# Row units cut into quarters and set among the light units of a streaming encoder block

## The chip, the cores and the metric

The kernel runs on the 8 cores of one Trainium2 chip. Every core reads all the weights and computes 64 of the 512 tokens of the output; the cores exchange nothing. The metric is the device time in microseconds (us) of the slowest core. Below, TensorE is called PE, VectorE DVE, ScalarE ACT, GpSimd POOL and SyncE SP, as the profile does.

## The reference

One layer, all float32, 512 tokens, width 2048:

```python
h = rmsnorm(x, norm1)
proj = h @ w_in                                     # 2048 x 11336
u_pool, c_b, c_c, c_x, q, k, v, qi, ki, wi, gates = split(proj)
a = multiscale_pool(u_pool, pool_w, pool_scale)     # windows of 2, 4, 8, 16 tokens
b = c_b * causal_conv3(c_c * c_x, conv_w)
c = sparse_attention(rmsnorm(q), rmsnorm(k), v, qi, ki, wi, topk=128)   # 8 heads of 128
g = sigmoid(gates)
merged = g0 * (a @ w_pool_out) + g1 * (b @ w_conv_out) + g2 * (c @ w_attn_out)
x = x + merged @ w_o
x = x + square(relu(rmsnorm(x, norm2) @ w_ff1)) @ w_ff2      # 8192 wide
```

Keys and values are needed by every core for all 512 tokens, everything else only for the core's own 64 (and 16 before them).

## The kernel before

**The stream.** The weights are cut into 253 units, numbered 0 to 252, of 1 MB each (unit 0 is half of one). SP issues all their transfers, in one order (`LOADS`), each into a buffer of a ring. A light unit ("cols") holds weights that multiply the core's own 64 tokens; PE takes it as it landed, in 4 matmuls of 512 columns that the trace shows as 8 instructions, with a 128x64 stationary tile. A row unit ("rows") holds the 128 columns of one key or value head for all 512 tokens. It is multiplied in three terms: ACT copies a quarter of it rounded into `w_hi` (L928), DVE subtracts to get `w_lo` (L1141), and PE runs 4 tiles x 3 matmuls a quarter (L805 to L807), 48 for the unit, with a 128x128 stationary tile. There are four pairs of `w_hi` and `w_lo`.

**The order.** PE works the units in the order of `UNITS`. Row units 1 and 2 come first; the others are units 20, 30, 40, 49, 57, 65, 72, 79, 85, 90, 94, 98, 103 and 104, with 9, 9, 9, 8, 7, 7, 6, 6, 5, 4, 3, 3, 4 and 0 light units ahead of them (`SHARES`). Each row unit runs in one piece; 103 and 104 run together, quarter by quarter. Units from 105 on are light only: the rest of the attention projection, then the output projection, and from unit 125 the MLP. Small steps (transposes, scores, logits, softmax parts) hang behind given units in `PE_AFTER`, `ACT_AFTER` and `DVE_AFTER`; each engine runs its list in order. A row unit and most small steps use the five PSUM banks in turn (`TURN`).

**The ring.** Nine buffers (`RAWS`) serve the row stage. A light unit's buffer is free when PE has used it; a row unit's when its last quarter has been split. Three late buffers are free only when the last logits are masked (behind unit 95), one when unit 102 is used, one behind the third weighing, and four lie where the split activations were and come free with the quarters of units 103 and 104. `ring()` sorts the buffers by the unit that frees them, and SP waits for each load's buffer in that order, so one late buffer holds back every load behind it. In this table the load of unit 100 takes the buffer of 91, 101 that of 92, 102 that of 93, 103 that of 94 and 104 that of 95. Behind the last first use of the four buffers (unit 121 here) SP waits for all of unit 104, and issues the residual `x_res`, 512 KB:

```python
                if item == X_RES_BEHIND:
                    await_unit(sp, LAST_ROWS)
                    sp.dma_start(x_res[:], xres).then_inc(res_landed, 16)
```

**The head.** While the first rows run, DVE adds up the squares of all tokens (`all_add`, L1130 and L1135) and then those of the core's own (`own_sums`, L1090). PE needs both (L608 to L616) ahead of the first light unit, and the loads of units 10 and 11 need `own_sums`, as they take the place of its input.

Of the kernel before, what the change touches and what calls it, by code (L numbers as in the profile page):

```python
# [11 lines left out]
P = 128  # L12
CORES = 8
T = 64
# [99 lines left out]
def pieces(u):  # L114

    if UNITS[u][0] == "cols":
        return range(2)
    return range(1) if UNITS[u][1] == "ki" else range(4)


HEAD = 2
TOGETHER = (LAST_ROWS - 1, LAST_ROWS)
ORDER_OF_PIECES = [(1, 0), (1, 1), (1, 2), (0, 0), (1, 3)]
ORDER_OF_PIECES += [(u, c) for u in range(HEAD, TOGETHER[0]) for c in pieces(u)]
ORDER_OF_PIECES += [(u, c) for c in range(4) for u in TOGETHER]
ORDER_OF_PIECES += [(u, c) for u in range(LAST_ROWS + 1, NU) for c in pieces(u)]
USED = {piece: n + 1 for n, piece in enumerate(ORDER_OF_PIECES)}
SPLIT_PIECES = [(u, c) for u, c in ORDER_OF_PIECES if UNITS[u][0] == "rows" and UNITS[u][1] != "ki"]
SPLIT_NO = {piece: n for n, piece in enumerate(SPLIT_PIECES)}
# [23 lines left out]
def plan():  # L153
# [3 lines left out]
    def at(table, u, *names):  # L157
# [5 lines left out]
    at(dve, -1, ("ki_lo", 0), ("all_lo", 0), ("split_lo", 0), ("all_lo", 1), ("split_lo", 1), ("all_lo", 2),  # L163
       ("split_lo", 2), ("all_lo", 3), ("split_lo", 3), ("own_gain", 0), ("split_lo", 4), ("split_lo", 5),
       ("all_add", 1), ("split_lo", 6), ("split_lo", 7), ("gain", 0),
       ("all_add", 2), ("all_add", 3), ("own_sums", 0))
    early = 8
    at(act, HEAD, ("k_take", 0), ("ki_take", 0))
    k1 = ROW_AT["k", 1]
# [3 lines left out]

    when = HEAD
    for piece in range(early, len(SPLIT_PIECES)):
        when = max(when, SPLIT_PIECES[piece][0] - 2, SPLIT_PIECES[piece - PARTS][0])
        at(act, when, ("split_hi", piece))
        at(dve, when, ("split_lo", piece))

# [100 lines left out]


PE_AFTER, ACT_AFTER, DVE_AFTER = plan()
LOADS = [("unit", 0), ("x", 0), ("unit", 1), ("x", 1), ("x", 2), ("x", 3)] + [("unit", u) for u in range(2, NU)]
RAWS, LATE_RAWS, MORE_RAWS = 9, 5, 4
FIRST_MORE = RAWS + LATE_RAWS
X_DONE = (1.5, 1.6, 1.7, 1.8)
OWN_RAWS = (RAWS - 2, RAWS - 1)
KEYS_DONE = next(u for u, steps in PE_AFTER.items() if ("logits", PAIRS - 1) in steps) + 2
PAIR_2_DONE = next(u for u, steps in PE_AFTER.items() if ("weigh", 2) in steps)
LATE_FROM = (KEYS_DONE, KEYS_DONE, KEYS_DONE, LAST_OWN, PAIR_2_DONE)  # L290


def freed_behind(b):

    return (b - FIRST_MORE) // 2


def ring():

    free = [(2.3 if b in OWN_RAWS else -1.0, b) for b in range(RAWS)]  # L300
    free += [(LATE_FROM[i] + 0.1, RAWS + i) for i in range(LATE_RAWS)]
    free += [(LAST_ROWS - 0.7 + 0.25 * freed_behind(b), b) for b in range(FIRST_MORE, FIRST_MORE + MORE_RAWS)]
    held, count, out = {}, {}, []
    for kind, i in LOADS:
        free.sort()
        _, b = free.pop(0)
        out.append((b, count.get(b, 0), held.get(b)))
        count[b] = count.get(b, 0) + 1
        held[b] = (kind, i)
        free.append((X_DONE[i] if kind == "x" else float(i), b))  # L310
    return out


RING = {load: place for load, place in zip(LOADS, ring())}
X_RES_BEHIND = [load for load in LOADS if RING[load][0] >= FIRST_MORE and RING[load][1] == 0][-1]

ROW_STEPS = {u: [UNITS[u][1:]] for u in ROW_AT.values()}
ROW_STEPS.update({TOGETHER[0]: [UNITS[u][1:] for u in TOGETHER], TOGETHER[1]: []})
ORDER = [s for u in range(-1, NU) for s in ROW_STEPS.get(u, []) + PE_AFTER.get(u, [])]
SMALL = {s: n for n, s in enumerate(s for s in ORDER if s[0] not in ("ki", "k", "v"))}  # L320
TURN = {s: n for n, s in enumerate(ORDER)}
# [18 lines left out]
def build(nc, w, xT, xoT, xres, cst_dram, out):  # L340
# [3 lines left out]
    with ctx:  # L344
# [3 lines left out]
        def at(name, shape, dt, offset=None):  # L348
            size = 4
            for n in shape[1:]:  # L350
                size *= n
            if offset is None:
                offset, top[0] = top[0], top[0] + -(-size // 32) * 32
            return nc.alloc_sbuf_tensor_at(name, shape, dt, offset=base + offset)
# [57 lines left out]
        ss_junk = at("ss_junk", [P, S], F32, Z3 + 4 * KBY)  # L412

        r_row2 = at("r_row2", [P, S], F32)
        nat = at("nat", [P, S], F32)
        mask = at("mask", [P, S], F32)
        Z6 = top[0]
        qT = at("qT", [P, HEADS, T], F32)
        cst_late = at("cst_late", [P, C_N - C_LATE], F32)
        top[0] = Z6 + 8 * KBY  # L420

        Z7 = top[0]
        own = at("own", [P, KT, TH], F32)
        bT = at("bT", [P, 4, T], F32)
        aT = at("aT", [P, NW, T], F32)
        dT = at("dT", [P, NW, T], F32)
        raw += [at(f"raw{RAWS + i}", [P, 2, PIECE], F32, z) for i, z in enumerate((Z4, Z5, Z6, Z7, Z2 + 4 * KBY))]
        raw += under_split_x

# [59 lines left out]
        def await_small(eng, step):  # L489
            eng.wait_ge(small_made, SMALL[step] + 1)  # L490
# [7 lines left out]
        def await_unit(eng, u):  # L498
            eng.wait_ge(used, USED[u, pieces(u)[-1]])
# [42 lines left out]
        @block.sync  # L542
        def _(sp):
            def load(item):
                b, n, before = RING[item]
                if before is None:
                    if b >= FIRST_MORE:
                        sp.wait_ge(used, USED[LAST_ROWS, freed_behind(b)])
                    elif b == RAWS + 4:
                        await_small(sp, ("weigh", 2))  # L550
                    elif b == RAWS + 3:
                        await_unit(sp, LAST_OWN)
                    elif b >= RAWS:
                        sp.wait_ge(logit_ready, PAIRS)
                    elif b in OWN_RAWS:
                        sp.wait_ge(own_ready, 1)
                        sp.wait_ge(own_squared, 1)
                        sp.wait_ge(own_summed, 1)
                elif before[0] == "x":
                    sp.wait_ge(all_lo_done, 4 * before[1] + 4)  # L560
                    sp.wait_ge(all_squared, before[1] + 1)
                elif before[1] == 0:
                    sp.wait_ge(ki_lo_done, 1)
                elif UNITS[before[1]][0] == "rows":
                    sp.wait_ge(lo_done, SPLIT_NO[before[1], 3] + 1)
                else:
                    await_unit(sp, before[1])
                if item == ("unit", 0):
                    sp.dma_start(raw[b][:, 0, :], w[0][:, 0:PIECE]).then_inc(raw_landed[b], 16)
                elif item[0] == "x":  # L570
                    sp.dma_start(raw[b][:].rearrange("p s (k t) -> p (s k) t", t=S),
                                 xT[:, 4 * item[1]:4 * item[1] + 4]).then_inc(raw_landed[b], 16)
                elif item == ("unit", NU - 1):
                    sp.dma_start(raw[b][:, 0, :], w[NU - 1][:, 0:PIECE]).then_inc(raw_landed[b], 16)
                    sp.dma_start(raw[b][:, 1, :], w[NU - 1][:, PIECE:]).then_inc(last_half_landed, 16)
                else:
                    sp.dma_start(raw[b][:].rearrange("p s c -> p (s c)"), w[item[1]]).then_inc(raw_landed[b], 16)

            sp.dma_start(cst[:, 0:C_HEAD], cst_dram[:, 0:C_HEAD]).then_inc(head_landed, 16)
            for item in LOADS:  # L580
                load(item)
                if item == ("unit", 2):
                    sp.dma_start(h_own[:], xoT).then_inc(own_landed, 16)
                if item == ("unit", HEAD + 2):
                    sp.dma_start(cst[:, C_HEAD:], cst_dram[:, C_HEAD:C_LATE]).then_inc(cst_landed, 16)
                    sp.dma_start(cst_late[:], cst_dram[:, C_LATE:]).then_inc(cst_late_landed, 16)
# [4 lines that stand above are left out]
            for n in range(2):  # L591
                sp.wait_ge(y_ready, n + 1)
                sp.dma_start(out[n], y[n][:]).then_inc(out_written, 16)
            sp.wait_ge(out_written, 2 * 16)

        @block.tensor
        def _(pe):
# [209 lines left out]
                    mm = pe.matmul(o, wh, all_lo[:, k, :], start=False, stop=last)  # L807
                return mm

            def rows(u, kind, n):  # L810
                bank_for((kind, n))
                for c in range(4):
                    piece = SPLIT_NO[u, c]
                    pe.wait_ge(lo_done, piece + 1)
                    row_tiles((kind, n), piece, c).then_inc(used, 1)

            def rows_together():

                for u in TOGETHER:
                    bank_for(UNITS[u][1:])  # L820
                for c in range(4):
                    for u in TOGETHER:
                        piece = SPLIT_NO[u, c]
                        pe.wait_ge(lo_done, piece + 1)
                        row_tiles(UNITS[u][1:], piece, c).then_inc(used, 1)

            def ki_tiles(tiles):

# [20 lines left out]

            head_rows()  # L850
            for u, unit in enumerate(UNITS):
                if u < HEAD:
                    pass
                elif unit[0] == "cols":
                    columns(u, *unit[1:])
                elif u == TOGETHER[0]:
                    rows_together()
                elif u == TOGETHER[1]:
                    pass
                else:  # L860
                    rows(u, *unit[1:])
                for name, i in PE_AFTER.get(u, []):
                    steps[name](i)

# [613 lines left out]
```

## Time and profile before

| what | value |
|---|---|
| median of 2 runs | 839.88 us (839.8 and 839.96) |
| the profiled execution's own time | 836.14 us |
| its span, slowest core (core 5) | 834.1 us; the eight cores 827.9 to 834.1 |
| PE busy | 681.2 us, 82% |
| DVE, ACT, POOL busy | 147.7, 133.7 and 9.4 us |
| read from memory | 271.04 MB, 326 GB/s over the span |
| the chain that ended last | PE 51%, transfers 45% |

The profiled execution took 836.14 us, 2.0 us more than its span, and 3.7 us less than the median of the two runs.

### The profile page before, as it was taken

To read this page: it belongs to the slowest core of one execution; us is meant where nothing else is said; L and a number is where in the kernel's file an instruction comes from. 1 tells how busy PE (TensorE), PEld (TensorE's weight loads), DVE (VectorE), ACT (ScalarE), POOL (GpSimd) and SP (SyncE) were. 2 spreads that over 40 slices of the span, in tenths; PEclk is the share of its full clock that TensorE was granted. 3 is DMA by queue.
4 is the path that set the end of the run, shared out by engine and by line. 5 is a ranking of instruction groups with operands and counts; after the bars stand their busy time and mean duration, and the time that the engine had idled before them with its cause. 6 is when DMAs were issued, how large, how long until landed. Compare 5 with 4: busy or idle time off the path is not lost.

```text
span 834.1 us, 7298 instructions; the slowest of 8 cores (827.9 to 834.1 us)
## 1 busy us (share of the span) xinstructions
PE 681.2 (82%) x3116; PEld 300.9 (36%) x3116; DVE 147.7 (18%) x247; ACT 133.7 (16%) x217; POOL 9.4 (1%) x19
## 2 busy tenths in 40 slices
PE   3999999999999999999999766666666656665756
PEld 2843536365555556666533211111111111111111
DVE  3852637310114123222110000000000000000000
ACT  3832122221113352323100000000000000000000
POOL 0000002010000000000000000000000000000000
PEclk9999999999999999999999999999999999999999
DMA  8999999989999998889999999999999999999995
GB/s 233 316 343 339 341 333 344 341 292 326 342 346 339 328 331 283 278 264 339 332 345 337 338 339 340 341 342 340 341 340 341 340 336 343 339 341 337 340 343 191
DMA packets 38192, 272.05 MB, mean 326 GB/s; under 512 B 4240, under 2 KB 4496, under 8 KB 5520
## 3 DMA queue, kind: packets, MB, share of 16 engines
q1 hardware_dynamic: 38160, 271.58, 96.8%
q8 instruction: 25, 0.41, 0.2%
q14 instruction: 7, 0.06, 0.0%
HBM read 271.04 MB, written 0.52 MB: 326 GB/s over the span
## 4 chain that ended last, share of the span: by engine, by line
PE 51%; DMA 45%; DVE 1%; ACT 1%; issue 0%; SPq 0%; ACTq 0%; DVEq 0%
DMA raw<-w 44%; PE banks L786 25%; PE banks L805 7%; PE banks L806 7%; PE banks L807 7%; PE banks L769 1%; DMA raw<-xT 1%; PE banks L832 1%; PE banks L834 1%; DVE all_sq L1130 1%; PE banks L671 1%; PE banks L706 0%; PE banks L655 0%; PE banks L684 0%; PE banks L692 0%; PE banks L716 0%
## 5 line engine op out<-in xcount | busy, mean ns | idle before, releaser
L786 PE MATMUL banks<-raw,f_st 128*64 128x512 f32 x512 | 125.3, 611 | 71.7 <-DMA raw<-w 71.7
L786 PE MATMUL banks<-raw,h2T 128*64 128x512 f32 x512 | 122.2, 603 | 60.4 <-DMA raw<-w 60.4
L786 PE MATMUL banks<-raw,own 128*64 128x512 f32 x608 | 143.6, 605 | 0.2 <-ACT sig L964 0.2
L805 PE MATMUL banks<-all_hi,w_hi 128*128 128x512 f32 x256 | 101.7, 397 | 0.0
L806 PE MATMUL banks<-all_hi,w_lo 128*128 128x512 f32 x256 | 100.1, 391 | 0.0
L807 PE MATMUL banks<-all_lo,w_hi 128*128 128x512 f32 x256 | 99.9, 390 | 0.0
L786 PEld LDWEIGHTS banks<-raw,f_st 128*64 128x64 f32 x512 | 31.4, 137 | 164.2 <-DMA raw<-w 127.2
L786 PEld LDWEIGHTS banks<-raw,h2T 128*64 128x64 f32 x512 | 31.8, 136 | 145.3 <-DMA raw<-w 103.2
L786 PEld LDWEIGHTS banks<-raw,own 128*64 128x64 f32 x608 | 39.5, 138 | 75.2 <-issue 74.9
L1141 DVE TENSOR_TENSOR w_lo<-raw,w_hi 128x512 fp32r<-128x512 f32 x64 | 40.6, 687 | 93.3 <-ACT w_hi L928 93.2
L805 PEld LDWEIGHTS banks<-all_hi,w_hi 128*128 128x128 f32 x256 | 48.3, 189 | 18.7 <-issue 8.3
L807 PEld LDWEIGHTS banks<-all_lo,w_hi 128*128 128x128 f32 x256 | 48.2, 188 | 10.4
L806 PEld LDWEIGHTS banks<-all_hi,w_lo 128*128 128x128 f32 x256 | 48.3, 189 | 9.6
L928 ACT ACTIVATE w_hi<-raw 128x512 fp32r<-128x512 f32 x64 | 35.7, 620 | 21.0 <-PE banks L807 14.7
L1319 DVE TENSOR_REDUCE st<-banks 128x1 f32<-128x2 f32 x1 | 0.2, 159 | 194.1 <-PE banks L736 194.1
L1301 DVE SCALAR_TENSOR_TENSOR y<-banks,st,x 128x512 f32<-128x512 f32 x2 | 1.5, 750 | 185.7 <-PE banks L786 185.7
L786 PE MATMUL banks<-raw,mT 128*64 128x512 f32 x128 | 28.1, 594 | 0.0
L975 ACT ACTIVATE f_relu<-banks 128x512 f32<-128x512 f32 x8 | 4.8, 597 | 136.0 <-PE banks L786 136.0
L832 PE MATMUL banks<-all_hi,ki_w 128*128 128x512 f32 x16 | 7.3, 458 | 13.5 <-ACT all_hi L916 13.5
L1023 ACT ACTIVATE k_sq<-banks 128x512 f32<-128x512 f32 x8 | 4.8, 595 | 70.5 <-PE banks L807 69.8
L786 PEld LDWEIGHTS banks<-raw,mT 128*64 128x64 f32 x128 | 9.0, 137 | 17.5 <-issue 17.5
L1033 ACT ACTIVATE head<-banks 128x512 f32<-128x512 f32 x8 | 4.8, 598 | 61.8 <-PE banks L807 61.8
(182 smaller groups left out, 351.7 us busy)
## 6 DMA issues: line engine op xcount, KB each, us to landing
raw<-w SPq DMA_DIRECT2D x251, 1024.0 KB, 22.1
raw<-xT SPq DMA_DIRECT2D x4, 1024.0 KB, 16.3
raw<-w SPq DMA_DIRECT2D x3, 512.0 KB, 28.7
h_own<-xoT SPq DMA_DIRECT2D x1, 640.0 KB, 22.8
cst_late<-cst SPq DMA_DIRECT2D x1, 640.0 KB, 10.1
x_res<-xres SPq DMA_DIRECT2D x1, 512.0 KB, 15.6
out<-y SPq DMA_DIRECT2D x2, 256.0 KB, 14.3
cst<-cst SPq DMA_DIRECT2D x1, 168.0 KB, 8.1
```

What stands on the lines that cost most here:

```text
L671: pe.matmul(o, qz[:, 2 * j:2 * j + 2, :].rearrange("p h t -> p (h t)"), kiT[:], start=True, stop=True).then_inc(small_made, 1)
L769: mm = pe.matmul(o[QUAD * q:QUAD * q + QUAD, :], own[:, k, 0:QUAD], moving, start=i == 0, stop=i == (KH if name[1] == 0 else KH // 2) - 1)
L786: mm = pe.matmul(acc_bank(name)[T * half:T * half + T, :], stationary(name, k), raw_of(("unit", u))[:, s, S * half:S * half + S], start=i ...
L805: pe.matmul(o, wh, all_hi[:, k, :], start=first, stop=False)
L806: pe.matmul(o, wl, all_hi[:, k, :], start=False, stop=False)
L807: mm = pe.matmul(o, wh, all_lo[:, k, :], start=False, stop=last)
L832: pe.matmul(o, ki_w[:, k, :, :].rearrange("p e c -> p (e c)"), all_hi[:, k, :], start=k == 0, stop=False)
L834: mm = pe.matmul(o, ki_w[:, k, :, :].rearrange("p e c -> p (e c)"), all_lo[:, k, :], start=False, stop=k == KT - 1)
L928: act.activation(w_hi[piece % PARTS][:], quarter_of(u, c), ACT.Copy).then_inc(hi_done, 1)
L975: act.activation(f_relu[n % 2][:], acc_bank(g), ACT.Relu).then_inc(acc_sem(g), 1)
L1130: dve.tensor_tensor(all_sq[0][:], all_sq[0][:], all_sq[c if c < 3 else 1][:], ALU.add).then_inc(all_added, 1)
L1141: dve.tensor_tensor(w_lo[piece % PARTS][:], quarter_of(u, c), w_hi[piece % PARTS][:].bitcast(F32), ALU.subtract).then_inc(lo_done, 1)
```

## The change

Each row unit from 20 on is cut into its four quarters. With three light units or more in front of it, quarter 0 now stands ahead of the third light unit before it, quarter 1 ahead of the second, quarter 2 ahead of the first, and quarter 3 where the unit stood. For units 103 and 104 the quarters of both stand there. So the order around unit 94 was 91, 92, 93, 94 and is now: quarter 0 of 94, 91, quarter 1, 92, quarter 2, 93, quarter 3. The row unit's load and its splits move forward with it, and its bank is taken at quarter 0.

One of the three late buffers, the third, is free with the product of the pooling (a small step behind unit 42) and not with the last logits; for this some tiles change their places (`nat`, `dT`, `qT`). The ring, sorted anew, has ten buffers from then on: the load of unit 107 takes the buffer of 97, those of 108 and 109 the two late ones that are left, 110 that of 98, 117 that of 101. The four buffers of the split activations are first used by units 112, 113, 115 and 116, so `x_res` now stands behind unit 116.

`own_sums` stands ahead of the third and fourth `all_add` on DVE.

```diff
+def mixed():
+    out = {}
+    for r in sorted(ROW_AT.values()):
+        if r < HEAD or r == TOGETHER[1]:
+            continue
+        lights = 0
+        while lights < 3 and UNITS[r - lights - 1][0] == "cols":
+            lights += 1
+        rows = TOGETHER if r == TOGETHER[0] else (r,)
+        for c in range(4):
+            out.setdefault(r - max(0, min(lights, 3 - c)), []).extend((u, c) for u in rows)
+    return out
+
+QUARTERS = mixed()
-ORDER_OF_PIECES += [(u, c) for u in range(HEAD, TOGETHER[0]) for c in pieces(u)]
-ORDER_OF_PIECES += [(u, c) for c in range(4) for u in TOGETHER]
-ORDER_OF_PIECES += [(u, c) for u in range(LAST_ROWS + 1, NU) for c in pieces(u)]
+ORDER_OF_PIECES += [piece for u in range(HEAD, NU) for piece in
+                    QUARTERS.get(u, []) + ([(u, c) for c in range(2)] if UNITS[u][0] == "cols" else [])]
+RUN_AT = {piece: u for u, quarters in QUARTERS.items() for piece in quarters} | {(1, c): 1 for c in range(4)}
...
-       ("all_add", 2), ("all_add", 3), ("own_sums", 0))
+       ("own_sums", 0), ("all_add", 2), ("all_add", 3))
...
-        when = max(when, SPLIT_PIECES[piece][0] - 2, SPLIT_PIECES[piece - PARTS][0])
+        when = max(when, RUN_AT[SPLIT_PIECES[piece]] - 2, RUN_AT[SPLIT_PIECES[piece - PARTS]])
...
+LOADS += [("unit", u) for u in dict.fromkeys(u for u, _ in ORDER_OF_PIECES) if u >= HEAD]
...
-LATE_FROM = (KEYS_DONE, KEYS_DONE, KEYS_DONE, LAST_OWN, PAIR_2_DONE)
+POOLED = next(u for u, steps in PE_AFTER.items() if ("pool_mm", 0) in steps)
+LATE_FROM = (KEYS_DONE, KEYS_DONE, POOLED, LAST_OWN, PAIR_2_DONE)
...
+                    elif b == RAWS + 2:
+                        await_small(sp, ("pool_mm", 0))
                     elif b >= RAWS:
                         sp.wait_ge(logit_ready, PAIRS)
...
+            def row_quarter(u, c):
+                step, piece = UNITS[u][1:], SPLIT_NO[u, c]
+                if c == 0:
+                    bank_for(step)
+                pe.wait_ge(lo_done, piece + 1)
+                row_tiles(step, piece, c).then_inc(used, 1)
...
             for u, unit in enumerate(UNITS):
+                for quarter in QUARTERS.get(u, []):
+                    row_quarter(*quarter)
+                if unit[0] == "cols":
                     columns(u, *unit[1:])
                 for name, i in PE_AFTER.get(u, []):
                     steps[name](i)
```

## Rows read from the trace of the kernel before

**Rows 1.** The page, 40 equal slices of the span: PE and DMA shares.

```profile
PE   3999999999999999999999766666666656665756
...
DMA  8999999989999998889999999999999999999995
```

**Rows 2.** Stretches: PE, PEld, DVE, ACT, POOL busy; PE clock, DMA share, GB/s.

```profile
50.00:60.00 10.00, 10.00 (x72) 3.97 (x70) 3.75 (x9) 5.25 (x8) 0.00 (x0) 0.85 1.01 344
...
320.00:330.00 10.00, 10.00 (x47) 4.37 (x46) 3.79 (x6) 3.78 (x7) 0.00 (x0) 1.00 0.72 233
340.00:350.00 10.00, 10.00 (x47) 5.69 (x44) 5.95 (x9) 5.96 (x8) 0.00 (x0) 1.00 0.77 244
354.00:358.00 4.00, 4.00 (x19) 2.11 (x20) 0.78 (x2) 1.93 (x4) 0.00 (x0) 1.00 0.58 217
358.00:362.00 4.00, 4.00 (x22) 1.43 (x20) 3.82 (x7) 0.83 (x3) 0.00 (x0) 1.00 0.41 143
```

**Rows 3.** The page, costliest groups: busy, mean ns of one, idle before and releaser.

```profile
L786 PE MATMUL banks<-raw,own 128*64 128x512 f32 x608 | 143.6, 605 | 0.2 <-ACT sig L964 0.2
L805 PE MATMUL banks<-all_hi,w_hi 128*128 128x512 f32 x256 | 101.7, 397 | 0.0
L1141 DVE TENSOR_TENSOR w_lo<-raw,w_hi 128x512 fp32r<-128x512 f32 x64 | 40.6, 687 | 93.3 <-ACT w_hi L928 93.2
```

**Rows 4.** The waits of SP's queue, 305 to 400 us: total, count, longest.

```profile
SPq L577 <- PE banks L786: 67.0, 16, 12.2
```

**Rows 5.** Timeline of SP's queue: start us, us, what; loads of units 104 to 110.

```profile
357.94 7.80 SPq L577 DMA_DIRECT2D raw<-w  x7
```

**Rows 6.** The chain that ended last, late row stage: start, us, what.

```profile
327.65 0.43 PE banks L805
...
338.75 3.58 PE banks L786 x16
...
344.91 0.43 PE banks L805
...
356.03 1.87 PE banks L786 x8
...
361.06 1.87 PE banks L786 x8
...
404.91 0.24 PE banks L807
```

**Rows 7.** The same chain: seven light units, row unit 65, light units.

```profile
228.11 12.17 PE banks L786 x56
240.28 0.43 PE banks L805
...
251.43 3.58 PE banks L786 x16
...
302.78 5.15 PE banks L786 x24
```

**Rows 8.** Timeline of PE inside row unit 85: 5th and 48th matmul.

```profile
309.75 0.39 PE L806 MATMUL banks<-all_hi,w_lo 128*128 128x512 f32 x1
...
319.51 0.39 PE L807 MATMUL banks<-all_lo,w_hi 128*128 128x512 f32 x1
```

**Rows 9.** Timeline of SP's queue: the residual's load.

```profile
405.17 0.33 SPq L589 DMA_DIRECT2D x_res<-xres  x1
```

**Rows 10.** The chain that ended last: the last transfer.

```profile
795.64 31.54 DMA raw<-w
```

**Rows 11.** Timelines of ACT, DVE and PE around the first sums.

```profile
35.54 1.26 ACT L897 ACTIVATE own_sq<-h_own 128x1280 f32<-128x1280 f32 x1
...
38.64 4.69 DVE L1130 TENSOR_TENSOR all_sq<-all_sq,all_sq 128x2048 f32<-128x2048 f32 x2 [1.45 <-ACT all_sq L921]
...
45.23 2.29 DVE L1090 TENSOR_REDUCE ms_sum<-own_sq 128x80 f32<-128x1280 f32 x1
...
47.67 0.28 PE L608 MATMUL banks<-ones,ms_sum 128*64 128x1 f32 x4 [1.88 <-DVE ms_sum L1090]
```

More of the change, by code:

```diff
@@ L282 @@
 PE_AFTER, ACT_AFTER, DVE_AFTER = plan()
-LOADS = [("unit", 0), ("x", 0), ("unit", 1), ("x", 1), ("x", 2), ("x", 3)] + [("unit", u) for u in range(2, NU)]
+LOADS = [("unit", 0), ("x", 0), ("unit", 1), ("x", 1), ("x", 2), ("x", 3)]
+LOADS += [("unit", u) for u in dict.fromkeys(u for u, _ in ORDER_OF_PIECES) if u >= HEAD]
 RAWS, LATE_RAWS, MORE_RAWS = 9, 5, 4
 FIRST_MORE = RAWS + LATE_RAWS
-X_DONE = (1.5, 1.6, 1.7, 1.8)
 OWN_RAWS = (RAWS - 2, RAWS - 1)
@@ L298, in ring @@
 def ring():
-    free = [(2.3 if b in OWN_RAWS else -1.0, b) for b in range(RAWS)]
-    free += [(LATE_FROM[i] + 0.1, RAWS + i) for i in range(LATE_RAWS)]
-    free += [(LAST_ROWS - 0.7 + 0.25 * freed_behind(b), b) for b in range(FIRST_MORE, FIRST_MORE + MORE_RAWS)]
+    done = {u: USED[u, pieces(u)[-1]] for u in range(NU)}
+    free = [(done[2] + 0.3 if b in OWN_RAWS else -1.0, b) for b in range(RAWS)]
+    free += [(done[LATE_FROM[i]] + 0.1, RAWS + i) for i in range(LATE_RAWS)]
+    free += [(USED[LAST_ROWS, freed_behind(b)] + 0.1, b) for b in range(FIRST_MORE, FIRST_MORE + MORE_RAWS)]
     held, count, out = {}, {}, []
@@ L309, in ring @@
         held[b] = (kind, i)
-        free.append((X_DONE[i] if kind == "x" else float(i), b))
+        free.append((done[1] + 0.1 * i if kind == "x" else done[i], b))
     return out
@@ L315 @@
 X_RES_BEHIND = [load for load in LOADS if RING[load][0] >= FIRST_MORE and RING[load][1] == 0][-1]
-ROW_STEPS = {u: [UNITS[u][1:]] for u in ROW_AT.values()}
-ROW_STEPS.update({TOGETHER[0]: [UNITS[u][1:] for u in TOGETHER], TOGETHER[1]: []})
+ROW_STEPS = {u: [UNITS[u][1:]] for u in range(HEAD)}
+ROW_STEPS.update({u: [UNITS[r][1:] for r, c in quarters if c == 0] for u, quarters in QUARTERS.items()})
 ORDER = [s for u in range(-1, NU) for s in ROW_STEPS.get(u, []) + PE_AFTER.get(u, [])]
@@ L414, in build @@
         r_row2 = at("r_row2", [P, S], F32)
+        mask = at("mask", [P, S], F32)
+        qT = at("qT", [P, HEADS, T], F32)
+        Z6 = top[0]
         nat = at("nat", [P, S], F32)
-        mask = at("mask", [P, S], F32)
-        Z6 = top[0]
-        qT = at("qT", [P, HEADS, T], F32)
         cst_late = at("cst_late", [P, C_N - C_LATE], F32)
-        top[0] = Z6 + 8 * KBY
+        dT = at("dT", [P, NW, T], F32)
         Z7 = top[0]
@@ L425, in build @@
         aT = at("aT", [P, NW, T], F32)
-        dT = at("dT", [P, NW, T], F32)
+        top[0] = Z7 + 8 * KBY
         raw += [at(f"raw{RAWS + i}", [P, 2, PIECE], F32, z) for i, z in enumerate((Z4, Z5, Z6, Z7, Z2 + 4 * KBY))]
@@ L808, in row_tiles @@
                 return mm
[L810 to L825, printed above, removed]
+            def row_quarter(u, c):
[4 more added lines that the diff above has]
+                row_tiles(step, piece, c).then_inc(used, 1)
             def ki_tiles(tiles):
@@ L851, in _ @@
             for u, unit in enumerate(UNITS):
-                if u < HEAD:
-                    pass
-                elif unit[0] == "cols":
+                for quarter in QUARTERS.get(u, []):
+                    row_quarter(*quarter)
+                if unit[0] == "cols":
                     columns(u, *unit[1:])
[L856 to L861, printed above, removed]
                 for name, i in PE_AFTER.get(u, []):
```

## The prediction

> **What bounds the kernel now.** I read the page's shares over time first. From the 23rd slice to the last but one, PE is busy five to seven tenths and the transfers nine or more: that half waits for weights. In slices 2 to 22 PE is full, the transfers at eight or nine tenths [rows 1]. So the end is set by when the transfers are done, and the time that can be won or lost is the time in which the queue of transfers stands still. I looked for that next, by stretches: the DMA share is below 1 at 320 to 330, 340 to 350, 354 to 358 and 358 to 362 us. The missing parts are 2.8, 2.3, 1.7 and 2.4 us, together 9.2 us [rows 2].
>
> Why does it stop there? In the row stage PE waits for next to nothing: 0.2 us ahead of all the light units' matmuls there, 0.0 ahead of the row tiles [rows 3]. So PE sets the pace, and SP waits for PE to free buffers: 67 us in 16 waits between 305 and 400, the longest 12.2 [rows 4]. That one ends at 357.94, when unit 95 is done and the load of unit 104 can go [rows 5]. At that moment eight of the nine buffers hold units 96 to 103. They have landed, for the queue has been running dry since 354 [rows 2]. The ring is simply full. From 357.94 on the transfers run with little pause until 827.18 [rows 10], and carry units 104 to 252 and the half-size residual: 149.5 MB in 469.2 us, **3.14 us a unit**.
>
> PE needs more than that here: from the start of unit 90 to that of 94, four units in 17.3 us (344.91 - 327.65), from there to the end of unit 97's work, again four, 18.0 (361.06 + 1.87 - 344.91) [rows 6], against 4 x 3.14 = 12.6 for the transfers. While the ring is full, the queue must stand about 5 us in each such group, in whatever order its parts run.
>
> From this follows the rule for the sum: **the time moves with the last stop of the queue**. A load that is k places further on in the queue than unit 104 may go 3.14 x k later than 357.94 at no cost; beyond that each microsecond counts once.
>
> **The change part by part.**
>
> *More switches on PE.* Inside a row unit a matmul starts every 0.227 us ((319.51 - 309.75) / 43) [rows 8], so 48 take 10.90. A light unit among its like takes 8 x 0.2146 = 1.72 (5.15 for 24) [rows 7]. Seven light units and row unit 65 should then take 12.02 + 10.90 = 22.92; they take 12.17 + 11.15 = 23.32 [rows 7]. The **0.40 us** is the price of one pair of switches, from light to row and back. It hides behind nothing, as PE is the engine that is late. The change makes a row unit into four pieces. Of the 14 row units, 103 and 104 stay together, so there were 13 pieces; now 13 x 4 = 52, less two, as the last quarter of 90 meets the first of 94, and that of 94 the first of 98. That is 50, 37 pairs more: 37 x 0.40 = **14.8 us** until the end of unit 104. The change shows no light unit alone between two quarters in the trace of before, so bounds: 0.20, what a row unit alone shows above 10.90 (338.75 - 327.65 = 11.10 [rows 6]), and 0.47, if the excess at each edge stacks up: the first row matmul 0.43 in place of 0.23 [rows 7], its last 0.1, a light unit 1.87 in place of 1.72 [rows 6]. I take 0.40, as it is measured over a whole pair; the ends give 7.4 and 17.4 us.
>
> The Trainium skill, TensorEngine Tiling, Key Properties, says that a change of the tiling mode drains TensorE; light units run 128x64 tiles and row units 128x128. The Trainium skill, TensorE: Matmul & The Clock Gate, Single matmul latency, puts the constant part of a lone warm matmul at 166 ns; with that as the price of a drain, an estimate from that page, 74 switches would be 12.3 us, and the time 2.5 us below my forecast.
>
> *Light units freed later.* Three quarters now stand ahead of a group's third light unit. For unit 97, which frees the buffer of unit 107, these are 3 x 12 x 0.227 = 8.2 us that came behind it before. Its load is three places behind that of 104. 34 of the new pairs lie ahead of it, 13.6 us.
>
> *The tenth buffer* is worth one place, 3.14 us, and is in that count: before, the buffer of 97 went to unit 106, now to 107. *The moved tiles* cost nothing; no engine's access changes.
>
> *Own sums sooner.* The squares are ready at 36.80 (35.54 + 1.26), the sums run only at 45.23, and PE idles 1.88 us for them [rows 11]. Put ahead of the two additions, they run from 36.80 to 39.1, and the additions, which began at 38.64 and ended where the sums began, move back by some 0.5, to 45.7. PE is done with its row at 45.79 (47.67 - 1.88) and goes straight on: **-1.9 us**. In the stretch behind, the granted clock is 0.85 on average [rows 2], so for a part of it at the lower of its two levels, 1.2 GHz, behind that idle time; without it the clock may not fall: 0 to 1.5 us (10 x 0.15) more, and I take 1.0. The loads of units 10 and 11 go sooner, but the queue stands still nowhere there, so this gives nothing. All in all -2.9.
>
> *The splits* are two light units ahead of their quarters as before, at 0.69 us for a DVE part [rows 3]; while PE works the two light units and the quarters between them they are covered. If the cover went, each quarter would wait.
>
> *The residual's place.* This is what is late next. SP issues `x_res` behind all of unit 104, and it now stands behind the load of unit 116, not 121. Unit 104 ended at 405.15 (404.91 + 0.24) [rows 6] and the residual went at 405.17 [rows 9]; now 405.17 + 14.8 - 2.9 = **417.1**. Queued behind that wait are the loads of unit 117 and all later ones, although buffers for them are free. Unit 117 is 13 places behind unit 104, which buys 13 x 3.14 = 40.8 us. The sum: 417.1 - 357.94 - 40.8 = **+18.4 us**.
>
> For comparison, unit 107: 361.06 + 1.87 + 8.2 + 13.6 - 2.9 = 381.8, three places: 381.8 - 357.94 - 9.4 = +14.5. It comes first and is the smaller, so the residual's wait decides, and the last stop of the queue is there.
>
> Against the profiled execution: 836.14 + 18.4 = 854.5. The median of the runs lies 3.7 higher, and I carry that over: **858.3 us**. With the bounds of the switch (7.4 and 17.4): 850.9 to 860.9.
>
> **The rivals.**
>
> *Even releases win.* In the row stage SP's waits of up to 12.2 us turn into waits of about 4.8 (a quarter, a light unit, a pair of switches). If the stops come from bursts, that is, if the queue runs dry only because buffers come free three at a time, then all 9.2 us vanish: 839.9 - 9.2 = 830.7, faster. It would be decided by whether the ring is full when the queue stops. For it speaks that each stop falls into a row unit; against it the full ring at 357.94, and 17.3 us of PE for 12.6 of transfers, which no order alters. The Trainium skill, Perfetto Trace Analysis, Optimization Strategy, says that interleaving regimes with different contended engines may improve a kernel; this rival is that rule, and the pace of these rows does not bear it out. Chance 0.10.
>
> *Switches are free between quarters*, as the weight load could run ahead in short pieces. Then unit 107 costs 361.06 + 1.87 + 8.2 - 2.9 - 357.94 - 9.4 = +0.9, and the residual 405.17 - 2.9 - 357.94 - 40.8 = +3.5: 843.4. Against it: the 0.40 shows in every group that I worked out. Chance 0.12.
>
> *The splits come late.* In-order lists on ACT and DVE now have single splits between softmax and scale steps. If each of the 40 quarters from row unit 57 on waited for one DVE part, 0.69 us [rows 3], PE would be 27.6 us later, and the time up to 886. Against it: two light units and a quarter or two, over 6 us, lie between split and use. Chance 0.08.
>
> **How the numbers follow.** Forecast 858.3, chance 0.70, itself 850.9 to 860.9. The range takes in the free switches below and a few late splits above: 843 to 863; the even releases (0.10) and most of the late splits (0.08) are left out. Two per cent, about what a measurement of this kernel can tell from no change, is 16.8 us: 823.1 or 856.7. Slower than that: two thirds of the forecast's 0.70, and the late splits, 0.08, 0.55 in all. Faster than that: 0.01, as even the even releases give only 9.2. Within it: 0.44.
>
> **What would show it.** In the profile after: PE without the 1.88 us ahead of the first sums; four row pieces a unit, with light units of about 1.9 between them, and the end of unit 104 near 417; SP's longest wait near the residual some 16 us; the DMA share well below 1 all through 320 to 420 and 1 from there on; the stretch from the residual's load to the last transfer as long as 136.5 x 3.14 = 429 us. I am wrong if unit 104 ends before 410 (the switches are cheaper), if the queue stands still less than before, or if PE shows waits for `w_lo`.

## The result, and the profile after

The kernel after takes 852.26 us, the median of nine runs (850.38 to 853.33); the kernel before took 836.75 in eight (834.59 to 839.96). The ratio is **1.0176 [1.0157, 1.0196]**, about 14.7 us more. The forecast was 858.3 us, 18.4 us more than before, with a range of 843 to 863. The profiled execution after took 850.75 us with a span of 849.0, against 834.1 before: 14.9 us more. All lines below are of core 0, the slowest.

First the page's shares of PE and of the transfers, in 40 equal slices of the span, to be held against [rows 1].

```profile
PE   3999999999999999999999666666666656666566
...
DMA  9999999999999997679899999999999999999995
```

The second half looks as it did, transfer-bound to the end. What is new is a deeper dent: slices 16 to 18, some 318 to 382 us, have the transfers at seven, six and seven tenths, where the kernel before had eight in each, with PE full beside them. The next view cuts that into stretches; its columns are those of [rows 2], with the DMA share last but one and GB/s last.

```profile
50.00:60.00 10.00, 10.00 (x84) 4.07 (x82) 4.43 (x10) 4.32 (x8) 0.00 (x0) 1.00 0.99 338
...
320.00:330.00 10.00, 10.00 (x46) 5.36 (x42) 4.72 (x8) 5.40 (x9) 0.00 (x0) 1.00 0.84 279
330.00:340.00 10.00, 10.00 (x45) 5.70 (x44) 2.77 (x4) 1.75 (x3) 0.00 (x0) 1.00 0.77 247
340.00:350.00 10.00, 10.00 (x43) 5.85 (x43) 2.08 (x3) 4.24 (x6) 0.00 (x0) 1.00 0.73 260
350.00:360.00 10.00, 10.00 (x44) 5.16 (x42) 1.26 (x2) 3.67 (x5) 0.00 (x0) 1.00 0.61 211
360.00:370.00 10.00, 10.00 (x45) 6.47 (x44) 5.43 (x9) 1.12 (x2) 0.00 (x0) 1.00 0.80 238
370.00:380.00 10.00, 10.00 (x45) 5.68 (x44) 4.06 (x8) 2.48 (x5) 0.00 (x0) 1.00 0.53 185
380.00:390.00 10.00, 10.00 (x45) 6.54 (x45) 1.38 (x2) 2.54 (x5) 0.00 (x0) 1.00 0.99 317
390.00:400.00 10.00, 10.00 (x47) 6.16 (x44) 2.68 (x4) 2.86 (x4) 0.00 (x0) 1.00 0.99 305
400.00:410.00 10.00, 10.00 (x57) 7.10 (x56) 0.00 (x0) 1.06 (x2) 0.00 (x0) 1.00 1.02 358
410.00:420.00 10.00, 8.34 (x54) 5.52 (x54) 1.38 (x2) 2.12 (x5) 0.00 (x0) 1.00 0.75 228
```

From 320 to 380, each stretch times what its share lacks of 1 gives 1.6, 2.3, 2.7, 3.9, 2.0 and 4.7 and, around the residual, 2.5 us: 19.7 us in which the queue stands, where [rows 2] gave 9.2. That is 10.5 of the 14.9 us. The rest lies earlier: from 280 to 320 us the four stretches of 10 us move 301, 299, 292 and 291 GB/s, with shares of 0.94 and more, where those of the kernel before moved 328, 345, 324 and 333. That is 1.47 MB less, 1.4 units or some 4.4 us. From 380 to 410 the share is back at 1, which the prediction had not: it expected a share well below 1 all through 320 to 420. PE's column reads 10.00 in all the stretches from 320 to 380: it is never short of work there, only slower.

Now the waits of SP's queue from 305 to 420 us (total, count, longest), which answer to [rows 4].

```profile
SPq L600 <- PE banks L809: 75.6, 18, 6.8
SPq L612 <- PE banks L830: 15.1, 1, 15.1
SPq L600 <- PE banks L830: 11.1, 2, 5.7
```

The same waits of the kernel before, over the same stretch:

```profile
SPq L577 <- PE banks L786: 78.2, 21, 12.2
SPq L577 <- DVE w_lo L1141: 10.3, 2, 9.2
SPq L589 <- PE banks L807: 9.2, 1, 9.2
```

The longest wait for a light unit fell from 12.2 to 6.8 us, so the releases are indeed more even, and the total of all waits is no smaller: 101.8 us against 97.7. The second line of the kernel after is the residual's wait behind unit 104, 15.1 us long; some 16 were forecast.

Two starts of SP's timeline answer to [rows 5] and [rows 9]: the load of unit 107, the first of ten, and the residual.

```profile
378.63 19.89 SPq L600 DMA_DIRECT2D raw<-w  x10
413.59 0.33 SPq L612 DMA_DIRECT2D x_res<-xres  x1
```

Last, the chain that ended last (start, us, what). It shows two light units among quarters, a quarter behind a small step, the end of unit 104 and the last transfer; [rows 6], [rows 7] and [rows 10] are its counterparts.

```profile
331.93 0.59 PE banks L722 x4
332.51 0.23 PE banks L828
...
335.28 1.87 PE banks L809 x8
337.15 0.43 PE banks L828
...
340.13 1.87 PE banks L809 x8
342.00 0.43 PE banks L828
...
413.33 0.25 PE banks L830
...
809.48 32.33 DMA raw<-w
```

The ledger of the prediction closes with these numbers. The residual went at 413.59 and the next load stands 13 places behind that of unit 104: 413.59 - 357.94 - 13 x 3.14 = +14.9 us, which is the difference of the spans. From the residual to the last transfer's end at 841.81 are 428.2 us, forecast 429. Unit 107 by the same rule: 378.63 - 357.94 - 9.4 = +11.3, the smaller of the two.

### The profile page after: what moved, and what is told of

Read it like the earlier page. It is cut to its first block, busy times and chain, and to the rows that moved or that the text cites. A ratio compares the mean times of both kernels' runs of the same rounds, so it can differ in the third digit from the quotient of the medians.

```text
span 849.0 us, 7302 instructions; the slowest of 8 cores (842.6 to 849.0 us)
## 1 busy us (share of the span) xinstructions
PE 691.7 (81%) x3116; PEld 293.5 (35%) x3116; DVE 149.4 (18%) x247; ACT 134.1 (16%) x217; POOL 9.4 (1%) x19
## 4 chain that ended last, share of the span: by engine, by line
PE 50%; DMA 48%; DVE 1%; ACT 1%; SPq 0%; issue 0%; ACTq 0%
DMA raw<-w 47%; PE banks L809 23%; PE banks L828 8%; PE banks L829 7%; PE banks L830 7%; DMA raw<-xT 2%; PE banks L792 1%; PE banks L694 0%; PE banks L729 0%; PE banks L707 0%; PE banks L715 0%; PE banks L739 0%; DVE all_lo L1130 0%; PE banks L678 0%; PE banks L722 0%; PE banks L847 0%
## 5 line engine op out<-in xcount | busy, mean ns | idle before, releaser
L809 PE MATMUL banks<-raw,own 128*64 128x512 f32 x608 | 145.8, 603 | 0.2 <-ACT sig L971 0.2
L828 PE MATMUL banks<-all_hi,w_hi 128*128 128x512 f32 x256 | 106.5, 416 | 0.1
L1148 DVE TENSOR_TENSOR w_lo<-raw,w_hi 128x512 fp32r<-128x512 f32 x64 | 43.1, 690 | 138.2 <-ACT w_hi L935 137.7
L809 PEld LDWEIGHTS banks<-raw,own 128*64 128x64 f32 x608 | 37.2, 136 | 69.1 <-issue 68.9
L935 ACT ACTIVATE w_hi<-raw 128x512 fp32r<-128x512 f32 x64 | 37.8, 623 | 50.7 <-PE banks L830 29.9
L809 PE MATMUL banks<-raw,cT 128*64 128x512 f32 x64 | 15.1, 602 | 0.0
## 6 DMA issues: line engine op xcount, KB each, us to landing
out<-y SPq DMA_DIRECT2D x2, 256.0 KB, 14.7
```

What stands on the lines that cost most here:

```text
L809: mm = pe.matmul(acc_bank(name)[T * half:T * half + T, :], stationary(name, k), raw_of(("unit", u))[:, s, S * half:S * half + S], start=i ...
L828: pe.matmul(o, wh, all_hi[:, k, :], start=first, stop=False)
L935: act.activation(w_hi[piece % PARTS][:], quarter_of(u, c), ACT.Copy).then_inc(hi_done, 1)
L1148: dve.tensor_tensor(w_lo[piece % PARTS][:], quarter_of(u, c), w_hi[piece % PARTS][:].bitcast(F32), ALU.subtract).then_inc(lo_done, 1)
```

## The experiments

My theory was the prediction's: the time moves with the last stop of the queue, the switches between light and row tiles on PE cost most, then come the late light units and the residual's wait. The rivals were uneven releases as the cause of the stops, switches at no cost, and late splits. The eight kernels below were run in two sessions, on two chips, with the kernel before at 843.62 us in one (e1 to e4) and 835.82 in the other (e6 to e9). So only ratios to the kernel before on the same chip are compared, and the microseconds given with them are the ratio's share of that time. The kernel before was not profiled in these sessions, so that the ledgers take its 357.94 from the first profile. Pairs of switches are counted here as in the prediction; the section behind this one counts them in the trace.

### The residual's load, six places later

The kernel after, with one line changed:

```diff
-X_RES_BEHIND = [load for load in LOADS if RING[load][0] >= FIRST_MORE and RING[load][1] == 0][-1]
+X_RES_BEHIND = ("unit", LAST_ROWS + 18)
```

> The changed kernel, with the residual issued behind the load of unit 122 in place of 116; nothing else differs. Theory (the time moves with the last stop of the queue, and that is now the residual's wait): the last stop becomes the load of unit 107, 378.6 us in the changed kernel, three places behind 357.94: 378.6 - 357.94 - 9.4 = +11.3 us against the kernel before, that is 3.5 us less than the changed kernel's +14.9, about 848; SP's wait of 15.1 us ahead of the residual holds back no load. Rival (the extra switches on PE count as such, wherever SP waits): the same as the changed kernel, 852.

Measured: 1.0143 [1.0115, 1.0171], +12.1 us (9.7 to 14.4). The two starts on SP's timeline, of unit 107 and of the residual, and the residual's wait:

```profile
380.20 0.33 SPq L600 DMA_DIRECT2D raw<-w  x1
...
415.16 0.33 SPq L612 DMA_DIRECT2D x_res<-xres  x1
```

```profile
SPq L612 <- PE banks L830: 3.9, 1, 3.9
```

The residual's wait shrinks from 15.1 to 3.9 us, and it now stands 19 places behind unit 104, so that it costs nothing: 415.16 - 357.94 - 59.7 is below zero. Unit 107 decides instead: 380.20 - 357.94 - 9.4 = +12.9, in a profiled execution 5.2 us longer than the median. The trace agrees with the theory, and most of the loss is there without the residual. The times alone do not tell the theory from its rival, by which the loss would stay at 14.7: they differ by 2.6 us, while the two intervals overlap.

### Whole row units ahead of the three light units

In the kernel after, all four quarters stand ahead of the third light unit. The light units come free later still, three at a time, and there are no more switches than before.

```diff
-            out.setdefault(r - max(0, min(lights, 3 - c)), []).extend((u, c) for u in rows)
+            out.setdefault(r - lights, []).extend((u, c) for u in rows)
```

> The changed kernel, but all four quarters of each row unit stand in one piece ahead of the three light units: the rows are as early as in the change, and there are no more switches than before. Theory (switches): unit 104 ends near 401, 13 us sooner than in the changed kernel; the loads of units 106 and 107 then come at +0.4 and -0.2 us against the kernel before, so the time is that of before within 1 us, 836 to 838. Rival (light units freed later are the cost, not the switches): every light unit is freed even later here than in the changed kernel, so 852 or more.

Measured: 1.0057 [1.0036, 1.0079], +4.8 us. That is some 10 us less than the kernel after, with light units freed later and in coarser lumps. So lateness and unevenness don't explain those 10 us; what the kernel after has and this one lacks is the pairs of switches, 37 by the prediction's count. The lines are unit 106's load, the last stop, and the residual.

```profile
368.07 0.33 SPq L600 DMA_DIRECT2D raw<-w  x1
...
397.57 0.33 SPq L612 DMA_DIRECT2D x_res<-xres  x1
```

The ledger: 368.07 - 357.94 - 2 x 3.14 = +3.9, and for the residual, 12 places behind, 397.57 - 357.94 - 37.7 = +2.0. The loss is larger than the 1 us that I expected, in part because moving a whole unit brings waits into PE that the kernel after has not; this is from PE's waits, 90 to 450 us:

```profile
PE banks L729 <- ACT head L1040: 1.0, 1, 1.0
...
PE banks L722 <- DVE prob_b L1269: 0.6, 1, 0.6
PE banks L739 <- issue: 0.6, 1, 0.6
```

### Halves in place of quarters

Two quarters ahead of the second light unit, two where the unit stood: 13 pairs more than before, not 37.

```diff
+            out.setdefault(r - (min(lights, 2) if c < 2 else 0), []).extend((u, c) for u in rows)
```

> The changed kernel, but row units are cut into halves: quarters 0 and 1 ahead of the second light unit before, 2 and 3 where the unit stood. 13 pairs of switches more than before and not 37. Theory (a fixed price of 0.35 us a pair): unit 104 ends at 405.2 - 4.4 + 4.5 = 405.3, the residual stands behind unit 116 as in the change: 405.3 - 357.94 - 40.8 = +6.5 us, about 843. Rival (no price per switch; the order alone costs): like the changed kernel, 852, or like the kernel before, 837.

Measured: 1.0089 [1.0063, 1.0115], +7.5 us (5.3 to 9.7). It lies between whole units and quarters, where the count of pairs puts it, but the pairs are not all of it. In the profiled execution, 1.2 us longer than the median, the residual went at 409.10, a ledger of +10.4, with one wait on PE that was not foreseen and, behind it, a lower granted clock:

```profile
PE banks L700 <- DVE score L1198: 2.6, 1, 2.6
```

```profile
80.00:90.00 10.00, 7.38 (x32) 2.37 (x31) 3.47 (x6) 2.67 (x5) 0.00 (x0) 0.97 1.00 347
90.00:100.00 10.00, 10.00 (x44) 5.90 (x44) 9.44 (x20) 0.00 (x0) 0.00 (x0) 0.86 1.00 341
```

The missing shares are worth 1.7 us. The score step stands behind two splits of row unit 20 in DVE's list, and these wait for the unit's transfer, which lands at 85.69.

### No quarters: the tenth buffer and the own sums together

```diff
+            out.setdefault(r, []).extend((u, c) for u in rows)
```

> The changed kernel with the row units in one piece where they stood before: what is left of the change are the tenth buffer and the sooner own sums. Theory (ring full, time moves with the last stop): PE 4.4 us sooner by the sums and the clock behind them, the load of unit 105 waits for unit 95 as that of 104 did, so one place, 3.1 us, more: 353.5 - 357.94 - 3.14 = -7.6 us, 829. Rival (the kernel is bound by its transfers and neither part shortens one): no change, 837.

Measured: 0.995 [0.9934, 0.9967], -4.2 us (-5.6 to -2.8). The expected -7.6 was missed; the other value, no change, is refuted as well. The tenth buffer is there: unit 105's load goes at 357.97, one place behind unit 104 and at the same time, -3.1 by the ledger. What is missing on the profiled core is the head start of the own sums. At the end of row unit 30 it is gone (138.56 us, against 138.53 before; ends of row units are taken as the start of the matmul behind them). The chain shows where, and beside it stand ACT's timeline, the waits of PE from 90 to 140 us and the stretch in which the longer one lies.

```profile
105.62 14.19 DMA raw<-w
119.81 2.13 issue
121.94 0.04 ACT w_hi L935
```

```profile
121.94 2.19 ACT L935 ACTIVATE w_hi<-raw 128x512 fp32r<-128x512 f32 x4 [2.14 <-issue]
124.04 1.39 ACT L949 ACTIVATE evac<-banks,st 128x512 f32<-128x512 f32 x2
```

```profile
PE banks L656 <- ACT evac L949: 1.9, 1, 1.9
PE banks L828 <- DVE w_lo L1148: 0.7, 1, 0.7
```

```profile
120.00:130.00 10.00, 8.05 (x35) 4.72 (x32) 6.49 (x16) 6.52 (x10) 0.00 (x0) 0.83 1.00 321
```

ACT works its list in order. The splits of row unit 30 wait there for the unit's transfer, issued at 105.62 and landed 16.2 us later, at 121.87 (the chain books the 2.13 us since ACT's last work as issue), and the evictions (L949) queued behind them come late for PE. The issue was 3.6 us sooner than before, the landing was not (121.96 before): an earlier PE meets a transfer that is no earlier. The wait for the evictions is 1.9 us, and behind it the granted clock is 0.83 for 10 us, worth 1.7. Together they are the 3.6 us that row unit 20 had been ahead (it ended at 102.63, before at 106.19); the 0.7 lies ahead of that end. All eight cores wait there, 0.7 to 2.0 us, and on two of them the clock falls, so the others keep a part of the lead.

### The own sums alone, and the tenth buffer alone

The first is the kernel before with the diff's line of DVE; the second is the kernel after with whole row units in their old place and `own_sums` last again.

```diff
-       ("all_add", 2), ("all_add", 3), ("own_sums", 0))
+       ("own_sums", 0), ("all_add", 2), ("all_add", 3))
```

> The kernel before, with the own sums ahead of the third and fourth addition and nothing else changed. First theory (PE is 4.4 us sooner from the first light unit on, by 2.1 us of idle time and the clock behind it, and keeps that to the last stop of the queue): -4.4 us. Second theory, formed on the run without quarters (ACT's split of row unit 30 waits for that unit's transfer, which lands near 121 us, and holds back the halo's eviction behind it; PE gives the lead back there): 0 us within 1, row unit 30 ends near 138.5 as before.

> The changed kernel with the row units in one piece where they stood before and the own sums late as before: the tenth buffer alone. Theory (the ring is full when the queue stops): one place in the queue, -3.1 us. Rival (the stops come from bursts, so one buffer more changes little): 0. Together with the run of the own sums alone it must give the -4.2 us of the run without quarters, if the parts add up.

Measured: 0.9973 [0.996, 0.9985] for the own sums, -2.3 us (-3.3 to -1.3), and 0.9971 [0.9956, 0.9987] for the tenth buffer, -2.4 us (-3.7 to -1.1). The buffer's 3.14 us lie within its interval and no effect is refuted. The own sums came out between the two values expected of them, and neither theory is borne out. The lead is not lost at row unit 30 here: on the profiled core that unit ended at 136.40, 2.1 us sooner than before, and row unit 20 at 104.05, also 2.1 sooner. Row unit 30's transfer landed at 117.9 to 121.2 on the eight cores, against 120.9 to 123.2 in the run without quarters, and PE waited at most 1.1 us there. On the profiled core the lead was small from the start, because the sums, put first, push the additions back, and PE waits for those:

```profile
PE banks L616 <- DVE all_sq L1135: 1.5, 1, 1.5
```

Together the two runs are -4.7, and the run with both gave -4.2: within their intervals they add up.

The second profile holds a finding on the clock. PE idles 1.88 us for the sums there, just as before [rows 11]; this is PE's timeline on core 2, whose profile it is:

```profile
47.56 0.28 PE L631 MATMUL banks<-ones,ms_sum 128*64 128x1 f32 x4 [1.88 <-DVE ms_sum L1097]
```

and these are the stretches from 50 to 60 us, as in [rows 2], of its cores 2 and 5:

```profile
50.00:60.00 10.00, 10.00 (x84) 4.09 (x82) 3.79 (x10) 5.14 (x8) 0.00 (x0) 1.00 1.00 348
...
50.00:60.00 10.00, 10.00 (x74) 3.99 (x72) 3.74 (x9) 5.26 (x8) 0.00 (x0) 0.86 1.00 348
```

Read over all cores from 40 to 60 us, the granted clock falls, for a part of the time to the lower of its two levels (1.2 and 2.4 GHz), in nine of sixteen (four of the kernel before, five here) and stays at 1.00 in the other seven, with the same idle time. Where it falls, the missing shares are worth 1.7 or 1.8 us each time: 0.91 and 0.92 on core 0 here are 0.9 + 0.8, 0.98 and 0.85 on core 5 before 0.2 + 1.5. In the eight kernels in which the own sums come sooner, all 64 cores show 1.00 from 40 to 60, also the three on which PE waits 0.9 to 1.5 us for the additions. So the 1.88 us bring the lower clock on about half of the cores, and the lead of the own sums is worth 1.9 us on some and 3.6 on others, less what the additions take back.

### Two row units only, ahead of their light units

Where the lead of the own sums is lost at row unit 30, that unit and unit 20 could run ahead of their three light units, and all the others stay where they were: no pair of switches more, and the small steps between get time.

```diff
+            out.setdefault(r - (lights if r in (20, 30) else 0), []).extend((u, c) for u in rows)
```

> The changed kernel, but only row units 20 and 30 stand ahead of three light units, each in one piece; all other row units are in one piece where they stood before. No more switches than before. Second theory (the own sums' lead is lost at row unit 30 because its transfer comes too late): with its load three places sooner the lead holds, row units 40 and later end 4 us sooner than before, and the time is 4.4 + 3.1 = 7.5 us below the kernel before. If the lead is lost for another reason: -3 to -4 as without quarters.

Measured: 0.9931 [0.9914, 0.9949], -5.8 us (-7.2 to -4.3), faster than both kernels and the lowest ratio of the study. Both values expected of it, -7.5 and -3 to -4, lie outside the interval. Row unit 40 ends at 171.15 us, against 174.71 before, so the lead is kept, 3.6 us and not the 4.4 expected. That the earlier place of the two units is what keeps it is not shown: the own sums alone kept their lead on this chip too, and the intervals of this run and of the run without quarters overlap. The last stop is unit 105's load, one place behind:

```profile
354.35 0.33 SPq L600 DMA_DIRECT2D raw<-w  x1
...
401.58 0.33 SPq L612 DMA_DIRECT2D x_res<-xres  x1
```

354.35 - 357.94 - 3.14 = -6.7 by the ledger. The same two units in quarters, six pairs of switches more:

```diff
+            out.setdefault(r - (max(0, min(lights, 3 - c)) if r in (20, 30) else 0), []).extend((u, c) for u in rows)
```

> As the run before this one, but row units 20 and 30 in quarters among their three light units, as the change has them. 6 pairs of switches more: theory, 6 x 0.35 = 2.1 us later at the end of unit 104 and in the time, so -5.4 us against the kernel before. Rival (switches cost nothing by themselves): -7.5 as with whole rows.

Measured: 0.9938 [0.9918, 0.9959], -5.2 us. The intervals overlap, so the time doesn't tell the two apart. In the profiles unit 105's load goes at 354.88, 0.5 us later than in whole units. That is the direction of six pairs, not their size of 2 us, and the traces show why. The profiled core here is done with row unit 2 at 44.79 us, the other at 45.69, a start 0.9 us sooner that no pair has to do with. From there to the end of unit 104 PE needs 1.4 us more in quarters, for four pairs by the trace's count and not six.

All kernels together test the rule of the last stop. The middle column is from each one's profile: start of the deciding load, less 357.94, less 3.14 a place.

| kernel | deciding load, places behind unit 104 | by the rule | by the ratio |
|---|---|---|---|
| after | behind the residual, 13 | +14.9 | +14.7 |
| residual later | unit 107, 3 | +12.9 | +12.1 |
| halves | behind the residual, 13 | +10.4 | +7.5 |
| whole units ahead | unit 106, 2 | +3.9 | +4.8 |
| own sums alone | unit 104, 0 | -2.1 | -2.3 |
| tenth buffer alone | unit 105, 1 | -4.5 | -2.4 |
| no quarters | unit 105, 1 | -3.1 | -4.2 |
| two row units in quarters | unit 105, 1 | -6.2 | -5.2 |
| two row units ahead | unit 105, 1 | -6.7 | -5.8 |

One execution stands against many here, and the two columns agree within 3 us, most within 1.1, over a span of 21. The rule leaves out how fast the stream behind the last stop runs, as the ratio does: from the deciding load to the last transfer a unit takes 3.19 to 3.22 us in the profiles of the first session and 3.13 to 3.15 in those of the second. The profiled core before lost 1.7 us to the clock and that of the tenth buffer nothing: against a core before that lost nothing, the rule would give -2.8 for it, near the -2.4.

## Why the prediction was right, and where it was off

**The rule was right.** PE paces the row stage, the ring is full, and the time moves with the last stop: the table above shows it in nine kernels. The steps that it named were found: the residual behind unit 116 decides, its wait is 15.1 us (some 16 forecast), the stretch behind it 428.2 us (429), and unit 107 comes second.

**The switches were mis-sized, by their count.** The term was 37 pairs x 0.40 = 14.8 us. From the end of row unit 20 to that of 104 PE needed 298.79 us before (404.98 - 106.19) and 310.47 after (413.40 - 102.93), 11.7 us more, with no wait of PE over 0.4 us and the granted clock at 1.00 in both. By the prediction's count 34 pairs lie in between, at 0.34. PE's timeline has fewer. There the tiles change to 128x128 from smaller ones 23 times before and 53 times after, 30 pairs more, and 11.7 / 30 = 0.39. So the price of 0.40 was right, and the count was too high.

What I left out is that small steps with 128x128 tiles stand among the light units. Before, such a step had light units on both sides. In the chain after, one of them (331.93) is followed by a quarter, whose first matmul takes 0.23 and not 0.43: step and quarter share a switch. A bare pair costs the price: from 335.28 to 340.13 in the chain after, a light unit and a quarter take 4.85 us, and without a switch they should take 1.72 + 12 x 0.227 = 4.44, so 0.41. (The upper bound of the price, 0.47, is 0.45 by the terms given for it.)

The count orders the other kernels too. The table has the profiled cores from the end of row unit 2 to that of 104, PE's waits and what the clock cost taken off; all five do the same work there.

| kernel | changes to 128x128 | PE's time, us |
|---|---|---|
| before | 32 | 355.2 |
| two row units ahead | 33 | 355.3 |
| two row units in quarters | 37 | 356.8 |
| halves | 42 | 358.7 |
| after | 64 | 367.8 |

So the change added 32 pairs, not 37, and some 12.5 us.

The rule drawn on for a second price, in the Trainium skill, TensorEngine Tiling (Array Packing), Key Properties, has a change of mode drain TensorE. The 0.43 at a change and the 0.23 where none takes place agree with that. The estimate that hung on the Trainium skill, TensorE: Matmul & The Clock Gate, Single matmul latency, 12.3 us for 74 switches, lay nearer to the 12.5 measured than my 14.8, but by luck: with the 64 switches of 32 pairs it would have been 10.6.

**The head was under-sized.** The term was -2.9 us: -1.9 of idle time and -1.0 of clock. The idle time is gone, as forecast: the step is at 45.58 in the timeline after, directly behind its row.

```profile
45.26 0.39 PE L830 MATMUL banks<-all_lo,w_hi 128*128 128x512 f32 x1
45.58 0.28 PE L631 MATMUL banks<-ones,ms_sum 128*64 128x1 f32 x4
```

Row unit 20 ended 3.3 us sooner (102.93 against 106.19) in spite of two pairs more by the trace, so the head gave some 4.0 us with 0.39 a pair. The granted clock makes up 1.7 of it, 0.2 and 1.5 in the stretches from 40 to 60: I had read the second stretch alone, and taken 1.0 of its 1.5. That the clock stays up without the idle time was right, and the experiments bear it out on all 64 cores. The row ahead of the step ended 0.1 us sooner (45.65 against 45.79), and the remaining 0.3 us is not settled. This holds for the profiled core before, one of those whose clock fell; over all runs and cores the own sums gave 2.3 us by themselves. The two terms together, -2.3 and -1.1, are 3.4 of the 3.5 us between the 18.4 forecast and the ledger's 14.9.

**The forecast's base.** Most of the rest of the miss (858.3 against 852.26) is not the change's: I added the change to the median of two runs, 839.88, and over eight runs the kernel before has 836.75, near the profiled execution's 836.14.

**Late light units.** Unit 107 was forecast at 381.8 and went at 378.63. Of its miss of 3.2 us the same two terms are 3.0, 1.9 for the pairs (30 by the trace and not 34 lie ahead of it) and 1.1 for the head, so that the 8.2 us of three quarters stand within 0.2. What lateness costs without switches, the run with whole units ahead bounds: it loses 4.8 us, 1.9 of them in the waits that it brought along, while the buffer and the own sums give back 4.2 as in the run without quarters, or 5.8 as in the run with two row units ahead, whose row units 20 and 30 stand as here. That puts the lateness at some 7 to 9 us (4.8 - 1.9 + 4.2 or + 5.8), an estimate, beside the 10 us from there to the quarters.

**The tenth buffer** was put at 3.14 us and measured at 2.4, with 1.1 to 3.7 as its interval. **The splits and the moved tiles** cost nothing, as said. PE's waits from 90 to 450 us have no `w_lo`, and their list is that of the kernel before without one wait of 0.4 us:

```profile
PE banks L739 <- DVE v_n L1276: 0.8, 1, 0.8
PE banks L746 <- ACT c_nat L1058: 0.6, 1, 0.6
PE banks L729 <- ACT head L1040: 0.3, 1, 0.3
PE banks L809 <- ACT sig L971: 0.2, 1, 0.2
```

**The rivals.** Even releases: refuted. They did become even, 6.8 us at the longest, and the queue stood still for 19.7 us and not for 9.2; the advice of the Trainium skill, Perfetto Trace Analysis, Optimization Strategy, that interleaving regimes may improve a kernel, isn't borne out here, where one engine paces both. Free switches: 843.4 would have been +3.5 us, and the interval of the kernel after begins at 13.1; the step from whole units to quarters, some 10 us, and the 12.5 us of PE's time above show their price. Late splits: no wait for `w_lo`.

## What to carry to other kernels

Where the engine that frees the buffers is the late one, look for the last load that stops, count its places behind the present last stop, and price an edit by what it does to that load alone. Interleaving two kinds of work on the late engine evens its releases and pays a switch at each border; count the borders first, small steps in between included, and try whole blocks in another place before pieces. A gain ahead of an in-order list can be lost at the next item that is no sooner, here a split that waits for its own transfer: the run without quarters lost it there on its profiled core, while the own sums alone kept theirs.

## What the runs showed of the hardware

A change between 128x64 and 128x128 tiles costs per border and not per piece of work: the first matmul of a quarter takes 0.43 us behind a light unit and 0.23 behind a step that already ran 128x128 tiles, and 30 pairs of such borders cost 11.7 us. The same 1.88 us of idle TensorE, after the same work, was followed by a lower granted clock on nine of sixteen cores and by none on seven, and the price was all or nothing: 1.7 to 1.8 us or zero. Later idle times did the same: 0.7 to 2.0 us near 126 us lowered the clock on two of eight cores in the run without quarters, those that waited longest, again for 1.7 us; with halves 3.1 us near 90 left it at 1.00 on one core, while 2.4 us near 88 lowered it on another. Where the own sums come sooner, no core of 64 showed it from 40 to 60 us, though three of them waited 0.9 to 1.5 us.
